# The odd layer's sums over later keys: from triangular products on TensorE to a scan of sigmoids on VectorE

## What was changed

Queries now lie on partitions, in four blocks (128, 256, 384 and 512 keys). k and v are stored with the positions reversed, so that keys after a given one come first. ScalarE writes two sigmoids of each block of scores (of minus and of plus the scaled score), GpSimd masks the diagonal 128 columns of both, VectorE runs a product scan over the first and multiplies it into the second, which gives the weights. TensorE transposes the weights, ScalarE copies them out of PSUM, and TensorE multiplies them with the values, 128 keys by 128 queries a call, into a bank of its own (6 or 7). The other work of the odd layer uses a ring of six banks instead of eight. A pair takes nine rounds, three with one projection each and six for the attention; lanes start three rounds apart, and the `front` lane makes two half units a round, from round 24 on. The calls of ScalarE's program change as those of VectorE's do (cut at "..."), as do the starts of the early splits.

```diff
--- before.py
+++ after.py
@@ -1646,15 +1646,16 @@
                  order=order)
 
 
-def front_tensor(K, M, pe, key, wname, name, hi, lo):
+def front_tensor(K, M, pe, key, wname, name, hi, lo, pace=1):
     yield
     unit = None
     for u in range(ND):
         unit = half_tensor(K, M, pe, key, wname, u, 0, hi, lo, unit, name if u == 0 else None)
-        yield
-
-
-def front_vector(K, M, v, key, name, hi, lo):
+        if u % pace == pace - 1:
+            yield
+
+
+def front_vector(K, M, v, key, name, hi, lo, pace=1):
     split_vector(K, M, v, name, hi, lo, FRONT)
     yield
     for u in range(ND):
@@ -1663,16 +1664,18 @@
         v.wait_ge(*K.done("pe", *key, 0, u))
         v.tensor_tensor(M.X[u], M.X[u], K.bank(*key, 0, u), ALU.add).then_inc(
             *K.tell("dve", *key, 0, u, frees=(*key, 0, u)))
-        yield
-
-
-def front_scalar(K, M, a, layer, name, hi):
+        if u % pace == pace - 1:
+            yield
+
+
+def front_scalar(K, M, a, layer, name, hi, pace=1):
     split_scalar(K, M, a, name, layer, hi, FRONT)
     yield
     for u in range(ND):
         if u % 2 == 0:
             weight_hi(K, M, a)
-        yield
+        if u % pace == pace - 1:
+            yield
 
 
 def back_tensor(K, M, pe, key, wname, name, hi, lo, rows):
@@ -2404,10 +2407,16 @@
 OD = ("n", 4)
 
 
-def sb_parts(L, hh, j):
-
-    tile, o = {3: (L.w[hh], 384), 1: (L.w[hh], 0), 2: (L.w[2], hh * 256), 0: (L.w[3 + hh], 0)}[j]
-    return tile[:, o:o + T - j * 128]
+def sb_place(tiles, i, hh):
+
+    nk = i * 128 + 128
+    if i < 2:
+        return tiles[i % 2][0][:, hh * nk:hh * nk + nk]
+    return tiles[i % 2][hh][:, 0:nk]
+
+
+def sb_groups(i):
+    return [(0, 1)] if i < 2 else [(0,), (1,)]
 
 
 def sb_tensor(K, M, pe, z, L, r):
@@ -2420,39 +2429,47 @@
     yield
     dense(K, M, pe, (*k, "v"), "sb_w_in", 16 + z, hi, lo)
     yield
-    turn_tensor(K, M, pe, (*k, "v"), L.w[3])
+    turn_tensor(K, M, pe, (*k, "v"), L.pt[1][0])
     v3 = r3(L.v, 4)
-    for j in (3, 2, 1, 0):
-        q0, n = j * 128, T - j * 128
-        for hh in range(2):
-            hp = slice(hh * 64, hh * 64 + 64)
-            b = K.take(*k, "s", j, hh)
-            pe.wait_ge(*K.clear(*k, "s", j, hh))
-            if j == 3 and hh == 0:
-                pe.wait_ge(*K.done("dve", *k, "q8"))
-                pe.wait_ge(*K.done("dve", *k, "k"))
-            mm(pe, b[:, 0:n], L.k[hp, q0:q0 + 128], L.q[hp, q0:T], True, False).then_inc(*K.tell("pe", *k, "s", j, hh))
-        yield
-        for hh in range(2):
-            b, sp, old = K.bank(*k, "s", j, hh), L.sp[hh][j % 2], L.sp[hh][1 - j % 2]
-            pe.wait_ge(*K.done("pool", *k, "sp", j, hh))
-            done = mm(pe, b[:, 0:n], M.C("ntri"), sp[:, 0:n], False, j == 3)
-            if j < 3:
-                if j < 2:
-                    pe.wait_ge(*K.done("dve", *k, "run", j + 1, hh))
-                done = mm(pe, b[:, 128:n], M.C("nones"), old[:, 0:n - 128], False, True)
-            done.then_inc(*K.tell("pe", *k, "c", j, hh))
-        yield
-    b = K.take(*k, "o")
-    pe.wait_ge(*K.clear(*k, "o"))
-    pe.wait_ge(*K.done("act", *k, "v", "t"))
-    pe.wait_ge(*K.done("act", *k, "aw", 0, 1))
-    for j in range(4):
-        for hh in range(2):
-            done = mm(pe, b[hh * 64:hh * 64 + 64, j * 128:T], v3[:, j, hh * 64:hh * 64 + 64], sb_parts(L, hh, j),
-                      j == 0, j == 3)
-    done.then_inc(*K.tell("pe", *k, "o"))
-    yield
+    o = K.take(*k, "o", bank=6 + z % 2)
+    for step in range(6):
+        i = step
+        if i < 4:
+            nk = i * 128 + 128
+            for hh in range(2):
+                hp = slice(hh * 64, hh * 64 + 64)
+                b = K.take(*k, "s", i, hh)
+                pe.wait_ge(*K.clear(*k, "s", i, hh))
+                if i == 0 and hh == 0:
+                    pe.wait_ge(*K.done("dve", *k, "k"))
+                mm(pe, b[:, 0:nk], L.q[hp, i * 128:i * 128 + 128], L.k[hp, T - nk:T], True, True).then_inc(
+                    *K.tell("pe", *k, "s", i, hh))
+        i = step - 2
+        if i >= 0:
+            if i == 0:
+                pe.wait_ge(*K.clear(*k, "o"))
+                pe.wait_ge(*K.done("act", *k, "v", "t"))
+            pe.wait_ge(*K.done("act", *k, "pt", i))
+            for m in range(i + 1):
+                for hh in range(2):
+                    pt = sb_place(L.pt, i, hh)
+                    done = mm(pe, o[hh * 64:hh * 64 + 64, i * 128:i * 128 + 128],
+                              v3[:, 3 - i + m, hh * 64:hh * 64 + 64], pt[:, m * 128:m * 128 + 128],
+                              i == 0 and m == 0, True)
+            done.then_inc(*K.tell("pe", *k, "pv", i))
+        i = step - 1
+        if 0 <= i < 4:
+            nk = i * 128 + 128
+            for g, heads in enumerate(sb_groups(i)):
+                b = K.take(*k, "t", i, g)
+                pe.wait_ge(*K.clear(*k, "t", i, g))
+                pe.wait_ge(*K.done("dve", *k, "w", i, heads[-1]))
+                for y, hh in enumerate(heads):
+                    for m in range(i + 1):
+                        done = tr(pe, M, b[:, y * nk + m * 128:y * nk + m * 128 + 128],
+                                  L.beta[i % 2][hh][:, m * 128:m * 128 + 128])
+                done.then_inc(*K.tell("pe", *k, "t", i, g))
+        yield
 
 
 def sb_vector(K, M, v, z, L):
@@ -2461,32 +2478,27 @@
     if z == 0:
         v.wait_ge(*K.done("act", *OD, "R"))
     evac(K, M, v, (*k, "q"), L.q, M.R)
-    v.wait_ge(*K.own("dve"))
-    v.tensor_scalar(L.q, L.q, 0.125, None, ALU.mult).then_inc(*K.tell("dve", *k, "q8"))
-    yield
-    for n, dst in (("k", L.k), ("v", L.w[3])):
+    yield
+    for n, dst in (("k", L.k), ("v", L.pt[1][0])):
         weight_lo(K, M, v)
-        evac(K, M, v, (*k, n), dst, M.R)
-        yield
-    for j in (3, 2, 1, 0):
-        n = T - j * 128
-        for hh in range(2):
-            b, sp = K.bank(*k, "s", j, hh), L.sp[hh][j % 2]
-            v.wait_ge(*K.done("act", *k, "ln", j, hh))
-            v.scalar_tensor_tensor(out=sp[:, 0:n], in0=b[:, 0:n], scalar=0.0, in1=sp[:, 0:n], op0=ALU.max,
-                                   op1=ALU.add).then_inc(*K.tell("dve", *k, "sp", j, hh))
-        yield
-        for hh in range(2):
-            b, sp, old = K.bank(*k, "s", j, hh), L.sp[hh][j % 2], L.sp[hh][1 - j % 2]
-            v.wait_ge(*K.done("pe", *k, "c", j, hh))
-            v.tensor_tensor(b[:, 0:128], b[:, 0:128], M.C("sbm"), ALU.add).then_inc(*K.tell("dve", *k, "diag", j, hh))
-            if 0 < j < 3:
-                v.tensor_tensor(sp[:, 128:n], sp[:, 128:n], old[:, 0:n - 128], ALU.add).then_inc(
-                    *K.tell("dve", *k, "run", j, hh))
-        yield
-    v.wait_ge(*K.done("pe", *k, "o"))
-    v.tensor_copy(M.Y[z], K.bank(*k, "o")).then_inc(*K.tell("dve", "Y", 4, z, frees=(*k, "o")))
-    yield
+        evac(K, M, v, (*k, n), dst[:, ::-1], M.R)
+        yield
+    for step in range(6):
+        i = step
+        if i < 4:
+            nk = i * 128 + 128
+            for hh in range(2):
+                keep, beta = L.keep[hh][:, 0:nk - 1], L.beta[i % 2][hh][:, 1:nk]
+                v.wait_ge(*K.done("pool", *k, "keep", i, hh))
+                v.tensor_tensor_scan(keep, keep, M.PV("one").to_broadcast([P, nk - 1]), 1.0, ALU.mult,
+                                     ALU.mult).then_inc(*K.tell("dve", *k, "run", i, hh))
+                v.wait_ge(*K.done("pool", *k, "beta", i, hh))
+                v.wait_ge(*K.own("dve"))
+                v.tensor_tensor(beta, beta, keep, ALU.mult).then_inc(*K.tell("dve", *k, "w", i, hh))
+        if step == 5:
+            v.wait_ge(*K.done("pe", *k, "pv", 3))
+            v.tensor_copy(M.Y[z], K.bank(*k, "o")).then_inc(*K.tell("dve", "Y", 4, z, frees=(*k, "o")))
+        yield
 
 
 def sb_scalar(K, M, a, z, L):
@@ -2500,49 +2512,51 @@
     weight_hi(K, M, a)
     yield
     turn_scalar(K, a, (*k, "v"), L.v)
-    for j in (3, 2, 1, 0):
-        n = T - j * 128
+    K.table = "sigmoid"
+    for step in range(6):
+        i = step
+        if i < 4:
+            nk = i * 128 + 128
+            for hh in range(2):
+                b = K.bank(*k, "s", i, hh)[:, 0:nk]
+                a.wait_ge(*K.done("pe", *k, "s", i, hh))
+                if i:
+                    a.wait_ge(*K.done("dve", *k, "w", i - 1, hh))
+                a.activation(L.keep[hh][:, 0:nk], b, ACT.Sigmoid, scale=-0.125).then_inc(
+                    *K.tell("act", *k, "keep", i, hh))
+                a.activation(L.beta[i % 2][hh][:, 0:nk], b, ACT.Sigmoid, scale=0.125).then_inc(
+                    *K.tell("act", *k, "beta", i, hh, frees=(*k, "s", i, hh)))
+        i = step - 1
+        if 0 <= i < 4:
+            nk = i * 128 + 128
+            if i >= 2:
+                a.wait_ge(*K.done("pe", *k, "pv", i - 2))
+            for g, heads in enumerate(sb_groups(i)):
+                dst = L.pt[i % 2][0][:, 0:2 * nk] if len(heads) > 1 else sb_place(L.pt, i, heads[0])
+                a.wait_ge(*K.done("pe", *k, "t", i, g))
```

(74 more changed lines are left out.)

## The program it belongs to

```python
def _odd_mixer(h, w_in, w_out):
    s = h.shape[1]
    pos = jnp.arange(s)
    q, k, v = jnp.split(h @ w_in, 3, axis=-1)
    q, k, v = _heads(q, SB_HEADS), _heads(k, SB_HEADS), _heads(v, SB_HEADS)

    def sb_block(i, qb):
        t = i * QBLOCK + jnp.arange(QBLOCK)
        strict = pos[None, :] < t[:, None]
        z = jnp.einsum('bhqd,bhkd->bhqk', qb, k).astype(jnp.float32) * SB_SCALE
        log_beta = jax.nn.log_sigmoid(z)
        log_keep = jnp.where(strict, jax.nn.log_sigmoid(-z), 0.0)
        between = lax.cumsum(log_keep, axis=3, reverse=True) - log_keep
        a = jnp.where(strict, jnp.exp(log_beta + between), 0.0)
        return jnp.einsum('bhqk,bhkd->bhqd', a.astype(v.dtype), v)

    o = _sweep(sb_block, (q,))
    return _merge(o) @ w_out
```

## Baseline

| what | value |
|---|---|
| median of 3 runs | 2077.18 us (2072.41 to 2078.16) |
| the profiled execution, its own time | 2069.56 us |
| its span in the trace | 2068.3 us |
| mean granted clock | 0.99 of full speed |
| TensorE (PE) busy | 1992.9 us, 96% |
| VectorE (DVE) busy | 1115.3 us, 54% |
| ScalarE (ACT) busy | 874.3 us, 42% |
| GpSimd (POOL) busy | 91.9 us, 4% |
| the odd layer's attention in the trace | 1241 to 1520 us |

### Profiler output for the unedited kernel

How to read it: one execution, slowest core, us unless ns; L and a number is a source line. 1 busy time by engine, 2 the same in 40 slices (tenths; PEclk the granted TensorE clock), 3 DMA queues, 4 the chain that set the end, 5 groups by cost and what they waited for, 6 DMA issues and landing times.

```text
span 2068.3 us, 28671 instructions
## 1 busy us (share of the span) xinstructions
PE 1992.9 (96%) x11590; PEld 1590.8 (77%) x11590; DVE 1115.3 (54%) x1893; ACT 874.3 (42%) x1561; POOL 91.9 (4%) x133
## 2 busy tenths in 40 slices
PE   8999998999899999999999999999999999999998
PEld 6766676878676799788888886767679978888887
DVE  7676587765664654553434453444565454344444
ACT  6245542453535443442323334565653354233232
POOL 1100012000000100000000000000020000000000
PEclk9999999999999999999999999999999999999999
DMA  6310010043120242122222231111123322332321
GB/s 231 102 32 32 32 61 21 8 153 102 33 80 21 82 132 98 67 100 97 99 92 102 92 102 62 61 43 61 51 92 126 99 72 92 102 102 92 102 93 61
DMA packets 55250, 169.64 MB, mean 82 GB/s; under 512 B 5904, under 2 KB 11600, under 8 KB 55120
## 3 DMA queue, kind: packets, MB, share of 16 engines
q1 hardware_dynamic: 55120, 167.82, 24.2%
HBM read 165.70 MB, written 2.10 MB: 81 GB/s over the span
## 4 chain that ended last, share of the span: by engine, by line
PE 65%; ACT 2%; DVE 2%; issue 0%; POOL 0%; ACTq 0%; DVEq 0%
PE ps L152 64%; PE ps L157 1%; DVE lo L1633 0%; DVE wr L171 0%; ACT wr L165 0%; ACT sa_sp L2512 0%; DVE lo L222 0%; ACT sa_sp L2510 0%; ACT sb_sp L2512 0%; ACT sa_sp L2515 0%; ACT sb_sp L2515 0%; ACT sb_sp L2510 0%; ACT hi L1627 0%; DVE X L1664 0%; DVE mla_pr L405 0%
## 5 line engine op out<-in xcount | busy, mean ns | idle before, releaser
L152 PE MATMUL ps<-hi,wr 128*128 128x512 f32 (+1 forms) x4632 | 1400.9, 382 | 19.4 <-DVE wr L171 15.0
L152 PEld LDWEIGHTS ps<-hi,wr 128*128 128x128 f32 x4632 | 856.6, 189 | 195.8 <-issue 15.1
L152 PE MATMUL ps<-lo,wr 128*128 128x512 f32 (+1 forms) x2316 | 875.7, 378 | 0.0
L152 PEld LDWEIGHTS ps<-lo,wr 128*128 128x128 f32 x2316 | 437.5, 189 | 82.5 <-issue 3.6
L171 DVE TENSOR_TENSOR wr<-raw,wr 128x1024 fp32r<-128x1024 f32 x293 | 365.3, 1247 | 163.8 <-ACT wr L165 163.7
L165 ACT ACTIVATE wr<-raw 128x1024 fp32r<-128x1024 f32 x293 | 308.3, 1053 | 320.2 <-PE ps L152 317.7
L1712 DVE TENSOR_TENSOR X<-X,ps 128x512 f32<-128x512 f32 x72 | 49.5, 687 | 165.4 <-PE ps L152 165.4
L2392 ACT ACTIVATE mlp<-mlp 128x512 f32<-128x512 f32 x64 | 40.5, 632 | 207.6 <-DVE mlp L2372 207.6
L2372 DVE SCALAR_TENSOR_TENSOR mlp<-ps,R 128x512 f32<-128x512 f32 x64 | 44.3, 692 | 90.1 <-PE ps L152 82.8
L2375 DVE TENSOR_TENSOR lo<-mlp,hi 128x512 fp32r<-128x512 f32 x64 | 44.3, 692 | 87.5 <-ACT hi L2396 87.5
L217 ACT ACTIVATE hi<-X,pv 128x512 fp32r<-128x512 f32 x48 | 34.1, 722 | 100.7 <-DVE X L1712 77.5
(11 more groups left out here) (730 smaller groups left out, 1949.1 us busy)
## 6 DMA issues: line engine op xcount, KB each, us to landing
raw<-d_w SPq DMA_DIRECT2D x128, 512.0 KB, 3.5
raw<-d_wkv SPq DMA_DIRECT2D x32, 512.0 KB, 3.5
raw<-d_w_in SPq DMA_DIRECT2D x30, 512.0 KB, 3.5
raw<-d_sb_w_in SPq DMA_DIRECT2D x24, 512.0 KB, 3.5
raw<-d_ev_w_in SPq DMA_DIRECT2D x16, 512.0 KB, 3.5
raw<-d_wq SPq DMA_DIRECT2D x16, 512.0 KB, 3.5
raw<-d_wo SPq DMA_DIRECT2D x16, 512.0 KB, 3.5
X<-d_xT SPq DMA_DIRECT2D x16, 256.0 KB, 5.0
```

The source lines that it names most:

```text
L152: return pe.matmul(out, lhsT, rhs, start=start, stop=stop, skip_group_check=True)
```

## Measured

New time over old: 0.9831, so faster.

| what | before | after |
|---|---|---|
| median | 2077.67 us (2072.41 to 2082.33, 4 runs) | 2039.53 us (2035.26 to 2044.71, 4 runs) |
| ratio to before | | 0.9831, 95% interval 0.9807 to 0.9854 |
| profiled span | 2068.3 us | 2037.4 us |
| mean granted clock | 0.99 | 0.987 |
| odd layer's attention and second half of its output projection | 320.2 us | 281.3 us |

The kernel is 38.1 us faster; the two medians stand as 0.9816 to 1, inside the interval of the ratio. The last line is read in the traces between two landmarks that both kernels have: VectorE's copy of the first q out of PSUM (at 1247.2 us before, 1255.2 us after) and the first scaling of `mv` in the next layer (1567.4 and 1536.5 us). This stretch became 38.9 us shorter, so the whole gain lies in it.

The account below looks back on a forecast made before the run. The prediction took TensorE as the bound of the odd layer's attention (272.03 of 279.00 us busy). With 33 us less TensorE work and 5 us given back for waits: 2077 - 33 + 5 = 2049 us, range 2038 to 2065.

Parts of the forecast that it names:

- The price of the sums: Odd layer's attention, TensorE: removing two triangular sums, 2,048 columns a head, saves 3.4 us a head, 54 us for sixteen heads.
- The transposes: Added on TensorE: ten a head, one record of 128 columns each at 0.11 us; 160 make 17.6 us.
- The value products: On TensorE, cut into 320 records of 128 columns instead of 128 longer ones: up to 10 us, 4 taken.
- The score products: On TensorE in the odd layer's attention: they keep their columns, so no term was added for them.
- The waits: 5 us added to the time for waits on the six-bank ring, one table load and the tail.
- the table load: One table load, a part of the 5 us given back, with no size of its own.
- the tail: End of the stage, where only the output projection covers the last pair; part of the 5 us given back.
- What counts is TensorE's work: Odd layer's attention: TensorE is the bound, busy 272.03 of 279.00 us, so its work sets the time.
- the other engines keep room: VectorE comes to about 150 us and ScalarE falls to about 115 us, both well under 245 us.
- ScalarE's fall to about 115 us: Odd layer's attention: ScalarE's busy time falls from 155 us to about 115 us, well under 245 us.
- VectorE: Odd layer's attention: from 128 to about 150 us; scan 2.1 ns a column, fixed part near 130 ns.
- The rival: In rounds with a 512-column scan VectorE lags; with dearer value products the time ends at 2086 us; slower: 0.04.

## Looking back

### Why the prediction was right, and where it was not

The forecast was 2049 us, from 33 us less work on TensorE and 5 us given back in waits. Measured were 2039.5 us, faster by 38.1 us, inside the range, 1.5 us above its lower end.

**The main cause.** The sums over later keys left TensorE, which was busy for 311.67 of 320.2 us of the stage (the odd layer's attention and its output projection, to the start of the next layer). Put back as dead work in the kernel after, with the score products still side by side, they made the stage 54.8 us longer (the kernel took 2093.4 against 2039.5 us). But TensorE could give this time back only because ScalarE's work shrank in the same change: with the sums taken out of the kernel before and its ScalarE steps left, the time fell to 2070.2 us only, and with Abs, Exp and Ln cut to one Exp as well it fell to 2032.0 us. The old stage (320.2 us, and 313.1 without the sums) had two limits within some 7 us of each other: TensorE's work, and the chain over ScalarE with the lower clock that came with TensorE's idle time. The change moved both. Whether the smaller load of ScalarE or its shorter row of steps counts for more, no run parts.

**The price of the sums** was put at 54 us, from two f32 records a call and 106 ns per 128 columns of a record. Counted from the start of each product to the start of the next, they took 59.0 us in the kernel before, 5 us more than their columns. As dead work they took 59.0 us too, and the stage grew by 54.8, as TensorE's other products and its idle time were 4.2 us shorter in that run.

**The transposes** were put at 17.6 us, 0.11 us each. They took 19.4 us, 0.121 each. Mis-sized by 2 us.

**The value products** were given 4 us for their cut into short calls. It held: from 18.4 to 22.4 us.

**The score products** were to keep their cost. They took 1.4 us more (22.9 to 24.3), and the projections with the transposes of v 1.4 us less.

TensorE's net work was thus forecast 33 us smaller, and its busy time fell by 35.6 us (59.0 - 19.4 - 4.0): the sums were 5 us dearer than priced and the transposes 2.

**The waits** are the step that failed. "I give back 5 us" for the six-bank ring, the table load and the tail; TensorE's idle time in the stage fell instead, from 8.5 to 5.3 us. That is 8 of the 11 us by which the stage beat the forecast. In its place the runs showed two things that shorten the waits. With the lanes four rounds apart instead of three the profile had 10.6 us idle instead of 5.3 (the kernel's times, 2044.1 and 2039.5 us, overlap between executions, so this part is small and not firm); and with ScalarE's former load put back TensorE's idle time before the last half of the projection went from 2.6 to 13.8 us.

**"What counts is TensorE's work", and "the other engines keep room".** Right for the kernel after, wrong as a reading of the kernel before. ScalarE's 155 of 279 us looked like room. With the sums taken out of the kernel before there was none: Abs, Exp and Ln on four blocks followed each other in a round, then VectorE and GpSimd, for 7.3 us, in which TensorE had 6.7 us of other work. It idled for 30.5 us of the stage and ran at a mean clock of 0.93 in its first 258 us. In the kernel after the room was real: two sigmoids, neither waiting for the other, stand in place of three steps in a row, and ScalarE has 46.5 us less to do in the stage. With ScalarE's load back at 147 us the time was 2060.5 us, 21 us worse. The prediction booked ScalarE's fall to about 115 us as a matter of course (it was 99.9 us up to the end of the projection's first half, against 148.8 before); it was a condition of the gain. The forecast came out without pricing it because the same change that took the sums away also lightened ScalarE; in that it was luck.

**VectorE** was put at about 150 us with a scan at 2.1 ns a column. It was busy for 145.9 us up to the last addition of the projection's first half, and the scan took 2.1 ns a column (455 ns for 127 columns, 1,262 for 511), with a fixed part of 188 ns by these two and not 130. A plain add on the same kind of tile took (416 - 281) / 128 = 1.05 ns a column in the kernel before. The Trainium skill ("DVE: opcode table, instruction layouts, handler registers and perf-mode slots", section "Datapath and trigger behaviour") says that the built-in scan program runs at half throughput; the trace agrees.

**The rival**, VectorE behind its work and TensorE waiting over 1 us in each of thirty rounds, did not come: of TensorE's waits in the stage, one of 1.1 us was for the weights that VectorE makes. The rounds were shorter than the 9 us that the prediction gave them (thirty in 223.7 us and one projection, under 8 us each), and VectorE still kept up.

### What to carry to other kernels

Before a bound engine's work is priced as time, ask what would bound the stage without it: here 59 us of TensorE's work were worth 7 us alone and 47 us once ScalarE's chain was cut too, both with some 14 us of small products left in their place. A mean busy share of 56% gives no room if the work comes as three dependent steps inside one round; read one round of the chain of waits. Where two products use different halves of the array, keep them next to each other, and keep dead work of an experiment out from between them.

### What the runs showed of the hardware

- Score products of two heads, 64 rows each on different halves of the rows, run at the same time when issued one behind the other: 1.06 us for both heads' four records of 512 columns, and 1.06 us for one head's two when other products stood between. Over the stage the separation cost 27.9 us, of which 23.3 in the score products (47.0 against 23.7 us from start to start) and most of the rest in the products put between them (65.3 against 59.0 us). The Trainium skill ("TensorEngine Tiling (Array Packing)", section "Key Properties") says that different tiles of the array can load weights and multiply in parallel; the trace agrees for this pair.
- Idle time of TensorE went with a lower clock: in the kernel before without the sums, TensorE idled for 30.5 us of the stage at a mean granted clock of 0.95; with ScalarE's steps cut it idled for 6.5 us at 0.99, and was busy for 15.5 us less with the same products. Single stretches of 20 us follow this only roughly (0.83 with 4.6 us idle and 1.00 with 0.7, but 0.99 with 3.2).
- GpSimd's mask of 128 columns took 292 ns on average before, and up to 1,223 ns after; 128 masks were busy for 62.2 us, 64 for 18.7. The trace shows when: 59 masks began while VectorE was at an instruction with all its inputs in SBUF, 41 of them inside a scan, and these ended 85 to 90 ns after the scan's end; 16 began inside a multiply and ended 148 to 153 ns after its end. The other 69 took 284 to 295 ns, also where a scan began right behind them. In the kernel before, 13 masks began while VectorE was at an instruction that reads PSUM, and kept their 292 ns. A mask of this kind (start us, length us) below the scan inside which it began:

```profile
1280.63 1.08 DVE L2493 TENSOR_TENSOR_SCAN sa_keep<-sa_keep,pv 128x383 f32<-128x383 f32 x1 [1.10 <-POOL sa_keep L2550]
...
1281.07 0.72 POOL L2550 TENSOR_SCALAR_AFFINE_SELECT sa_keep<-sa_keep 128x128 f32<-128x128 f32 x1 [0.17 <-ACT sa_keep L2525]
```

- Writing a tile with its columns reversed cost VectorE nothing: 692 ns for v reversed, 692 ns for q in order.
- A product of two columns in f32 is not free: about 0.11 us a record (four records from 1352.53 to 1352.96 us with the sums left out).
